# Recurrent mixer of a decoder layer: the head mean taken off the turned values instead of off the output

**Trace summary.** How to read it: one execution, slowest core, us unless ns; L and a number is a source line. 1 busy time by engine, 2 the same in 40 slices (tenths; PEclk the granted TensorE clock), 3 DMA queues, 4 the chain that set the end, 5 groups by cost and what they waited for, 6 DMA issues and landing times. The chain is left out here.

```text
span 2676.8 us, 37785 instructions
## 1 busy us (share of the span) xinstructions
PE 2579.6 (96%) x16103; PEld 1415.8 (53%) x16103; DVE 1174.6 (44%) x1887; ACT 528.6 (20%) x871; POOL 53.9 (2%) x64
## 2 busy tenths in 40 slices
PE   9999999999999999999999999999999899999996
PEld 5645547454557455574444886644456544443342
DVE  4445454746465464654467534455443411111013
ACT  3221221313131312211111235421100000000001
POOL 0000000000000000000000000000000000000002
PEclk9999999999999999999999999999998899999998
DMA  4111211121211212112153742244253699999997
GB/s 137 46 44 35 61 45 55 32 74 29 80 24 48 62 42 61 45 41 77 67 159 79 234 184 91 70 138 163 64 217 152 236 370 428 427 428 388 427 429 295
DMA packets 215189, 407.16 MB, mean 152 GB/s; under 512 B 65010, under 2 KB 166892, under 8 KB 202732
## 3 DMA queue, kind: packets, MB, share of 16 engines
q1 hardware_dynamic: 187008, 334.33, 34.5%
q10 hardware_dynamic: 22396, 49.94, 5.0%
q0 software_dynamic: 5616, 20.45, 2.0%
HBM read 329.60 MB, written 68.78 MB: 149 GB/s over the span
## 5 line engine op out<-in xcount | busy, mean ns | idle before, releaser
L2969 PE MATMUL own_pp<-moe_ring,own_xT 128*128 128x512 f32 (+1 forms) x608 | 239.7, 594 | 2.6 <-DVE own_xT L3108 2.6
L611 PE MATMUL rwkv_pp<-mix_hT,rwkv_wt_kv 128*128 128x512 f32 x512 | 223.0, 593 | 3.0 <-DVE rwkv_sq L1282 3.0
L611 PEld LDWEIGHTS rwkv_pp<-mix_hT,rwkv_wt_kv 128*128 128x128 f32 x512 | 96.1, 190 | 124.7 <-issue 124.7
L2969 PEld LDWEIGHTS own_pp<-moe_ring,own_xT 128*128 128x128 f32 (+1 forms) x608 | 93.6, 171 | 110.9 <-issue 107.4
L3140 DVE COPY own_hidT<-own_pp 128x512 f32<-128x512 f32 x23 | 15.9, 692 | 291.7 <-PE own_pp L2978 291.7
L2992 PE MATMUL own_pp<-moe_ring,own_hidT 128*64 128x512 f32 (+1 forms) x384 | 127.1, 594 | 0.8 <-DVE own_hidT L3140 0.8
L678 PE MATMUL rwkv_pp<-mix_hT,rwkv_side_raw 128*128 128x512 f32 x240 | 114.6, 615 | 4.9 <-DMA rwkv_side_raw<-w_in 3.2
L2721 PE MATMUL out_pp<-moe_ring,mix_hT 128*128 128x512 f32 x256 | 116.0, 603 | 3.3 <-DVEq L173 3.3
L611 PE MATMUL rwkv_pp<-mix_hT,mix_wp 128*128 128x512 f32 x256 | 111.7, 594 | 5.0 <-DVE rwkv_y_out L1377 4.1
L678 PE MATMUL rwkv_pp<-rwkv_TS,rwkv_side_raw 128*128 128x512 f32 x240 | 110.6, 603 | 0.0
L678 PE MATMUL rwkv_pp<-rwkv_TS,rwkv_side_sum 128*128 128x512 f32 x240 | 110.1, 601 | 0.5 <-issue 0.5
(11 more groups left out here) (462 smaller groups left out, 4248.8 us busy)
## 6 DMA issues: line engine op xcount, KB each, us to landing
moe_ring<-moe_w SPq DMA_DIRECT2D x54, 2048.0 KB, 26.0
mix_yAB<-moe_w SPq DMA_DIRECT2D x18, 2048.0 KB, 25.6
mix_hT<-moe_w SPq DMA_DIRECT2D x16, 2048.0 KB, 26.7
rwkv_side_raw<-w_in SPq DMA_DIRECT2D x20, 1024.0 KB, 5.5
s_y<-mix_yAB SPq DMA_DIRECT2D x24, 512.0 KB, 11.9
moe_ring<-moe_w ACTq DMA_DIRECT2D x6, 2048.0 KB, 8.5
s_y<-own_yo ACTq DMA_DIRECT2D x23, 512.0 KB, 10.2
rwkv_wt_kv<-w_in SPq DMA_DIRECT2D x16, 512.0 KB, 4.0
```

Of the source, the lines that this page charges most:

```text
L611: mm = pe.matmul(pp[:, bank, :], w[:, kt, :], hT[:, kt, h * HALF:(h + 1) * HALF], start=kt == 0, stop=kt == KT - 1)
L2969: mm = pe.matmul(pp[at, bank, :], xT[n % 2][:, kt, at], weights(w, n, h)[0][:, kt, :], start=kt == 0, stop=kt == KT - 1)
```

**Starting point.**

- time before, median of 3: 2673.16 us (2672.78 to 2676.82)
- profiled execution: its own time / its span: 2678.62 us / 2676.8 us
- granted TensorE clock, mean: 0.987
- TensorE (PE) busy: 2579.6 us (96%)
- VectorE (DVE) busy: 1174.6 us (44%)
- ScalarE (ACT) busy: 528.6 us (20%)
- DMA: 407.16 MB, mean 152 GB/s

**Reference program.**

```python
def wkv7_scan(r, decay, k, v, a, b):
    def step(S, inp):
        r_t, w_t, k_t, v_t, a_t, b_t = inp
        Sa = jnp.einsum('bhij,bhj->bhi', S, a_t)
        S = S * w_t[:, :, None, :] + Sa[..., None] * b_t[:, :, None, :] + v_t[..., None] * k_t[:, :, None, :]
        return S, jnp.einsum('bhij,bhj->bhi', S, r_t)
...
    y = wkv7_scan(rh, heads(decay), kh, vh, -kk, kk * ah)
    mean = jnp.mean(y, axis=-1, keepdims=True)
    var = jnp.mean(jnp.square(y - mean), axis=-1, keepdims=True)
    y = (y - mean) * lax.rsqrt(var + GN_EPS)
    y = y.reshape(Bsz, T, A_WIDTH) * lnx_w.astype(f32) + lnx_b.astype(f32)
    bonus = jnp.sum(rh * kh * r_k.astype(f32), axis=-1, keepdims=True) * vh
    y = y + bonus.reshape(Bsz, T, A_WIDTH)
    return (y * g.astype(f32)).astype(r.dtype)
```

**Change tried.**

`sum_mean` goes: one product with ones over 1,024 tokens per pair, two halves. `centre` no longer works on Y but on TT[:, :, 3, :]: after the last turned copy of the pair, VectorE sums 64 channels for each of 16 chunk units (a reduce of 1,024 elements a partition into 16), and subtracts the 64th part, broadcast along the row, in place. It stands after the last masks of the pair, ahead of `side_sums`. `z0` waits for it instead of for the copies; `ysquare` waits for Y alone; the waits that guard banks 5 and 6 are redrawn.

```diff
--- before.py
+++ after.py
@@ -364,6 +364,7 @@
         T1, T2, T3, T4 = (TS[:, i, :, :] for i in range(4))
         side_raw = k.sb("side_raw", [P, KT, 2 * P])
         side_sum = k.sb("side_sum", [P, 3, HK, P])
+        vmean = k.sb("vmean", [P, M])
         side_z = {n: k.sb(f"side_z{n}", [P, HALF]) for n in ("x", "e1", "e2")}
         scr = LY[:, :, :, :, :].rearrange("p c y j n -> p (c y j n)")
         pp = k.ps("pp", [P, 8, HALF])
@@ -393,10 +394,10 @@
         def sems(tag, names):
             return {n: k.sem(f"{tag}_{n}") for n in names.split()}
 
-        PM = sems("pe", "k w a r v kk rk g mean var gram turn Z0 X4 T4 N4 X5 N5 UT ER LY S Y")
+        PM = sems("pe", "k w a r v kk rk g var gram turn Z0 X4 T4 N4 X5 N5 UT ER LY S Y")
         PA = sems("act", "k r v sig icl sq P Pinv root yroot yq TT Z0 U LY")
         PV = sems("dve", "kadd kk cs ka kf radd rk2 vadd kmax rp kn kt pl Kh rt at b bt Bh bonus G UP step nb "
-                         "Xf T4 N4 N5 diag E RH S0 Sf Y Yc Yv Yp Yn Yl Yb Yg")
+                         "Xf T4 N4 N5 diag E RH S0 Sf Y vm vc Yv Yp Yn Yl Yb Yg")
         mu = ROWS["mu_a"][0]
         first = ROWS["w_decay0"][0]
 
@@ -694,10 +695,10 @@
 
             def project_k(p):
                 pe.wait_ge(wt_in[1], 16 * p + 16)
-                if p == 1:
-                    pe.wait_ge(PV["bonus"], 2)
-                if p >= 2:
-                    pe.wait_ge(PV["Yc"], p - 1)
+                if p in (1, 2):
+                    pe.wait_ge(PV["bonus"], 2 * p)
+                if p >= 3:
+                    pe.wait_ge(PV["Yg"], 2 * p - 4)
                 for h in range(2):
                     project(5 + h, wt[1], h).then_inc(PM["k"], 1)
 
@@ -748,19 +749,12 @@
                         pe.wait_ge(PV["Yv"], p + 1)
                     across(banks[h], lw[:, 2, :], lo[:, 1, :], h).then_inc(PM["g"], 1)
 
-            def sum_mean(p):
-                pe.wait_ge(PV["Y"], 2 * p + 2)
-                for h in range(2):
-                    if p:
-                        pe.wait_ge(PV["Yg"], 2 * p - 1 + h)
-                    elif h == 0:
-                        pe.wait_ge(PV["bonus"], 4)
-                    across(5 + h, one_bd, Y, h).then_inc(PM["mean"], 1)
-
             def sum_var(p):
                 pe.wait_ge(PA["yq"], p + 1)
                 if p + 2 < PAIRS:
                     pe.wait_ge(PA["icl"], 2 * (p + 2) + 2)
+                else:
+                    pe.wait_ge(PV["Yg"], 2 * p)
                 for h in range(2):
                     across(5 + h, one_bd, y_out, h).then_inc(PM["var"], 1)
 
@@ -813,7 +807,7 @@
 
             def z0(p, g):
                 pe.wait_ge(PV["G"], 4 * p + 4)
-                pe.wait_ge(PA["TT"], 8 * p + 8)
+                pe.wait_ge(PV["vc"], p + 1)
                 if g:
                     pe.wait_ge(PA["Z0"], 2 * p + 1)
                 else:
@@ -930,8 +924,6 @@
                 for jj in range(4):
                     grams(p, jj)
                     turn(p, 2 * jj)
-                    if jj == 1 and p:
-                        sum_mean(p - 1)
                     turn(p, 2 * jj + 1)
                 if p + 1 == PAIRS:
                     pe.wait_ge(PA["TT"], 8 * p + 8)
@@ -957,7 +949,7 @@
                     z0(p, 1)
                 for g in range(NG):
                     chunks(p, g)
-            sum_mean(PAIRS - 1)
+            pe.wait_ge(PV["Y"], 2 * PAIRS)
             lora_g(PAIRS - 1, (0, 3))
             side(4)
             sum_var(PAIRS - 1)
@@ -1021,7 +1013,7 @@
                 act.activation(y_out[:, :], y_out[:, :], ACT.Sqrt).then_inc(PA["yroot"], 1)
 
             def ysquare(p):
-                act.wait_ge(PV["Yc"], p + 1)
+                act.wait_ge(PV["Y"], 2 * p + 2)
                 if p:
                     act.wait_ge(y_stored, 16 * p)
                 act.activation(y_out[:, :], Y[:, :], ACT.Square).then_inc(PA["yq"], 1)
@@ -1368,9 +1360,13 @@
                 dve.tensor_copy(nb[:, :, :], tb[:, :, :].rearrange("p t s -> p s t")).then_inc(PV["nb"], 1)
 
             def centre(p):
-                dve.wait_ge(PM["mean"], 2 * p + 2)
-                dve.scalar_tensor_tensor(out=Y[:, :], in0=bank2(5), scalar=-1.0 / HEAD, in1=Y[:, :], op0=ALU.mult,
-                                         op1=ALU.add).then_inc(PV["Yc"], 1)
+                dve.wait_ge(PA["TT"], 8 * p + 8)
+                if p:
+                    dve.wait_ge(PV["vc"], p)
+                dve.tensor_reduce(vmean[:, :], TT[:, :, 3, :], AX.X, ALU.add).then_inc(PV["vm"], 1)
+                dve.wait_ge(PV["vm"], p + 1)
+                dve.scalar_tensor_tensor(out=TT[:, :, 3, :], in0=vmean[:, :].unsqueeze(2).to_broadcast([P, M, CH]), scalar=-1.0 / HEAD,
+                                         in1=TT[:, :, 3, :], op0=ALU.mult, op1=ALU.add).then_inc(PV["vc"], 1)
 
             def variance(p):
                 dve.wait_ge(PM["var"], 2 * p + 2)
@@ -1497,10 +1493,9 @@
             for p in range(PAIRS):
                 masks(p, 0)
                 masks(p, 1)
-                if p:
-                    centre(p - 1)
                 masks(p, 2)
                 masks(p, 3)
+                centre(p)
                 side_sums(LEAD_UNITS + 2 * p)
                 if p + 1 < PAIRS:
                     keys(p + 1)
@@ -1526,7 +1521,6 @@
                     chunks(p, g, other)
                 for _ in other:
                     pass
-            centre(PAIRS - 1)
             side_sums(SIDE_UNITS - 1)
             variance(PAIRS - 1)
             side_add(SIDE_UNITS - 1, "C11")
```

**After the run.** New time over old: 0.9932, so faster.

The changed kernel takes 2658.12 us (median, 2656.06 to 2659.03) against 2674.99 us for the kernel before, timed beside it (2672.78 to 2680.99): a ratio of 0.9932, with a 95% interval of 0.9914 to 0.9951. That is 16.9 us less, by the interval 13 to 23 us. The profiled execution took 2659.03 us, its span is 2657.2 us, and the mean granted clock 0.986 (0.987 before). TensorE's busy time fell from 2579.6 to 2568.6 us, VectorE's rose from 1174.6 to 1184.1 us.

The account below looks back on a forecast made before the run. TensorE's queue was taken to set the pace where the change acts, with VectorE's new passes hidden. Seven pairs at 1.72 us (12.0 us) plus 1.74 us at the end gave 13.8 us saved: 2659.4 us, range 2656 to 2665.

Parts of the forecast that it names:

- The price of the product: Mean's product in TensorE's queue: 1.72 us in each of seven pairs, 12.0 us; 1.74 us after the last chunk.
- VectorE's extra work: Behind each pair's last masks: subtraction about 1.2 us, reduce 1.2 to 1.8, one 1.23 us pass lost; about 3 us hidden.
- The rival of the forecast: New VectorE passes land on the path: eight times some 3 us, 24 against 13.8 saved, about 2683 us; slower: chance 0.02.
- The second place that it named: Side sums behind the new VectorE passes: the rival's other way for them to reach the path; no separate size given.
- fourteen steps of those products: Last pair, where no keys projection follows: fourteen side steps follow instead, and no new wait was expected.
- the sum: Product's removal from TensorE's queue: 12.0 us over seven pairs plus 1.74 us after the last chunk, together 13.8 us.

**Why the prediction was right.**

The forecast was 2659.4 us, 13.8 us less than the 2673.16 us that it started from; measured were 2658.12 us, 16.9 us less than the kernel before timed beside it. That the two times lie only 1.3 us apart is partly luck: the gain was 3.1 us larger than the 13.8 forecast, and the kernel before, timed again, 1.8 us slower than the starting figure.

**The main cause.** TensorE runs the mixer's program in order and is almost never idle there (its waits from 100 to 1345 us add up to 34 us), so a product that leaves its queue shortens the program by its place in the queue. The product with ones over the output took 1.72 us in each of seven pairs and 1.74 us at the end. With that product alone put back, its sums read by nothing, and everything else of the change kept, the kernel took 2674.49 us, 0.9992 of before: all of the gain that can be measured went with it.

**The price of the product was read rightly.** The forecast took the distance between the starts of the product and of what follows it (1.72 us), not the length of its row in the timeline (1.88 us); four times the mean length of one of its instructions (0.59 us) would have given 2.4 us, since the rows overlap. After the change the stretch from the first transpose of a pair to the product behind the turns is shorter by 1.71 to 1.73 us in each of the seven later pairs.

**VectorE's extra work was hidden, as forecast.** The forecast put the new passes at some 3 us, one lost, behind the next pair's keys projection of 13.90 us and in 12.02 us of idle time. They took 1.22 and 1.22 us and began 1.26 us after the masks, when the last turned copy was there; VectorE's idle time fell to 8.27 us. In a kernel that leaves both passes out, the transposes of all eight pairs start within 0.08 us of the same time, and with six more reduces per pair the first seven pairs were not slower. The reduce was forecast at 1.2 to 1.8 us from one of 225 elements in 0.39 us; it came out at the low end, the same as an elementwise pass over as many elements. The Trainium skill, "VectorE: DVE Perf Modes", section "The perf-mode tier table", says that a reduce exists only in the 1x mode, the mode of one element a cycle, and that an elementwise operation on two float32 tensors runs in that mode too. The trace agrees in that the two took the same time, 1,220 ns for the reduce and 1,224 ns for the subtraction.

**The rival of the forecast didn't come about.** It was that the passes land on the path in every pair, for some 2683 us. No wait for them appears. The second place that it named, the side sums behind the passes (VectorE's sums for the products of other mixers), is the real limit: in the last pair no projection follows, the side sums end at 1180.68 us and the product that reads them starts at 1182.54, so 1.86 us were left. For the last pair the forecast counted on fourteen steps of those products to cover the passes; they do cover the product on the turned values, but some of them read the side sums themselves, and that reader is the narrower one. With six more reduces per pair the last pair was the one that paid: 5.56 us of wait, and the mixer ended 7.82 us later.

**What the sum left out.** The mixer ended 17.17 us earlier, and the product explains 7 x 1.72 + 1.74 = 13.8. The other 3.4 us are at five places: the changed kernel saves 0.8 and 0.5 us in the second pair, 1.7 us in the fifth and 1.5 us in the last, and loses 1.1 us in the fifth. Those of the second and fifth pairs sit at "issue" waits of TensorE, for which the profile shows no releaser (0.52, 0.25 and 1.35 us before; one of 1.10 us after). In the last pair a wait of 3 us for a transfer comes in both kernels, and the eight matmul instructions behind it took 6.63 us at a granted clock of 0.57 of full speed before and 5.40 us at 0.67 after. VectorE's new passes don't make them: the kernel without any centring had the same issue wait of 1.10 us as the changed one, and was granted 1.00 behind the wait of 3 us. With the product with ones put back alone, 2.0 of the 3.4 us were lost again, with issue waits of 0.32 and 0.53 us and with the eight instructions behind the transfer in 6.55 us; so part of this gain goes with the product, though not by the length of its place in the queue. Why the issue waits stand where they do, and why the clock differs, is open. The interval of the ratio, 13 to 23 us, holds the 13.8 us as well.

**What to carry to other kernels.**

A linear step can be moved through a linear stage to where it is cheap: the mean over channels of the output is that of the values, and on the turned values it lies along the row, where VectorE takes it in 2.4 us of idle time, and the full engine, TensorE, loses a product of 1.72 us per pair. Price a pipelined product by the distance of the starts in the queue, and put new work on the idle engine ahead of the reader with the longest cover, then look at every later step of that engine in the one pass of the loop that differs: here the last pair had 1.86 us to spare where the seventh had 8.27. An experiment that leaves out work changes the data; where a later stage branches on the data, compare stage starts and not the whole time.

**What the runs showed of the hardware.**

A wait of TensorE can cost more than it lasts. In the last pair the engine idled some 3 us for a transfer, and the eight matmul instructions behind it took 6.6 us in the kernel before, 5.4 us in the changed one and 3.7 us in the kernel without centring, with a granted clock of 0.57, 0.67 and 1.00 over the stretch: 1.00 is the upper of the two levels, 1.2 and 2.4 GHz, and the other two are mixtures of both. A wait of 5.56 us, made with six extra reduces, was followed by twelve instructions in 7.1 us at 0.76 instead of 5.3 us at 1.00. The Trainium skill, "TensorE: Matmul & The Clock Gate", section "What's actually happening", says that the throttled state is the default and that activity releases it; the trace agrees where the clock fell behind an idle stretch and came back under products (1.00 again from 1213.2 us on in the changed kernel), and the 1.00 of the third kernel shows that an idle time of 3 us need not end in it.
